# A mixture-of-experts step: gate weights applied at the experts' outputs, and expert rows added to the residual stream by accumulating gather DMAs

### What does this kernel compute?

```python
def moe(h, w_router, b_router, w_gate, w_up, w_down):
    aff = jax.nn.sigmoid(h.astype(f32) @ w_router.astype(f32))
    ...
    _, idx = lax.top_k(jnp.where(in_group, biased, NEG_INF), TOP_K)      # TOP_K = 2 of 16 experts
    w_sel = jnp.take_along_axis(aff, idx, axis=-1)
    w_sel = w_sel / w_sel.sum(-1, keepdims=True)
    gates = jnp.einsum('nk,nke->ne', w_sel, jax.nn.one_hot(idx, N_EXPERTS, dtype=f32))
    a = jnp.einsum('nd,edf->nef', h, w_gate)
    b = jnp.einsum('nd,edf->nef', h, w_up)
    hid = jax.nn.silu(a) * b * gates[..., None].astype(h.dtype)
    return jnp.einsum('nef,efd->nd', hid, w_down)

def post_norm_block(x, mix, w_out, ...):
    h = layer_norm(ALPHA * x + mix @ w_out, ln1_g, ln1_b)                # ALPHA = 2 ** 0.25
    f = moe(h.reshape(-1, D_MODEL), ...).reshape(h.shape)
    return layer_norm(ALPHA * h + f, ln2_g, ln2_b)
```

### What does the change do?

Each row now carries 16 more numbers, its gate weights (HW = 1040), in SBUF and in `x_slots`. VectorE picks the weight of each slot out of the loaded rows, and the two copies out of PSUM multiply by it, so `y_park` holds weighted rows. After the scatters GpSimd multiplies h by ALPHA in place. In stage f each expert row is gathered straight onto that h by an indirect DMA that adds; the second of a tile waits until the first has landed. The diagonals and the matrix products of stage f are gone. ScalarE takes the sum and the sum of squares of each tile, VectorE centres and multiplies by the gain in one pass, and scales and adds the shift in another. The semaphores' declarations, the buffers' places and the overflow loop (weights, and 1/ALPHA on its rows) are left out below.

```diff
+HW = D + E
...
-        xT = sb("xT", [P, KD, TP])
+        rowbuf = sb("rowbuf", [P, NT * HW])
+        xT = rowbuf[:, 0:KD * TP].rearrange("p (k t) -> p k t", k=KD)
...
-        x_slots = nc.dram_tensor("x_slots", (E * CAP + 2 * TP, D), F32).ap()
+        x_slots = nc.dram_tensor("x_slots", (E * CAP + 2 * TP, HW), F32).ap()
...
-            xg = [arena[:, at + D * n:at + D * (n + 1)] for n in range(2)]
-            xr = arena[:, at + 2 * D:at + 3 * D]
...
+            xg = [arena[:, at + HW * n:at + HW * (n + 1)] for n in range(2)]
+            xr = arena[:, at + 2 * HW:at + 3 * HW]
...
+            wcol, wrest = mall[:, at:at + E], mall[:, at + E:at + E + E // 4]
...
-            h_all = xT[:, :, :].rearrange("p k t -> p (k t)").rearrange("p (t d) -> p t d", d=D)
+            h_row = rowbuf[:, :].rearrange("p (t d) -> p t d", d=HW)
+            h_all = h_row[:, :, 0:D]
+            gates_of = h_row[:, :, D:HW]
...
+            junk = [[arena[:, D * (2 * t + n):D * (2 * t + n + 1)] for n in range(2)] for t in range(NT)]
+            TAKEN = ("rest0", 0, 1, "rest1", 2, 3, 4, "rest2", 5, 6, 7, 8, "rest3", 9, 10, 11, 12, 13, 14, 15)
+            taken_no = {w: n + 1 for n, w in enumerate(TAKEN)}
...
                 def load_rows(e):
                     if e >= 2:
                         sp.wait_ge(s_xt, 2 * turn_no(e - 2) + 2)
+                        sp.wait_ge(s_wc, taken_no[e - 2])
                     sp.dma_start(xg[e % 2], x_slots[e * CAP:e * CAP + MAIN, :]).then_inc(s_xg[e % 2], 16)
 
                 def load_rest(g):
                     if g >= 1:
                         sp.wait_ge(s_xt, 2 * (5 * (g - 1)) + 2)
+                        sp.wait_ge(s_wc, taken_no[f"rest{g - 1}"])
                     for n in range(4):
...
-                            last = T.transpose(bank[4 + half][:, k * P:(k + 1) * P], src[:, 4 * half + k::KD], ident[:, :])
+                            last = T.transpose(bank[4 + half][:, k * P:(k + 1) * P], src[:, 4 * half + k:D:KD], ident[:, :])
...
-                for t in range(NT):
-                    s, b = t % SLOTS, t % 4
-                    rows = slice(0, min(P, TOK - t * P))
-                    pe.wait_ge(s_dg, 2 * t + 2)
-                    pe.wait_ge(s_ya[s], 16 * (t // SLOTS + 1))
-                    pe.wait_ge(s_yb[s], 16 * (t // SLOTS + 1))
-                    if t >= 4:
-                        pe.wait_ge(s_sum, t - 3)
-                    for half in range(2):
-                        cols = slice(512 * half, 512 * half + 512)
-                        for c, y in enumerate((ya, yb)):
-                            last = T.matmul(duo[b][rows, cols], dg[t][c][rows, rows], y[s][rows, cols],
-                                            start=(c == 0), stop=(c == 1))
-                    last.then_inc(s_w1, 1)
...
-                def low(no, dst):
+                def low(no, dst, weight, key):
                     act.wait_ge(s_dn, no + 1)
-                    S.copy(dst[:, 0:512], bank[6]).then_inc(s_yA, 1)
+                    act.wait_ge(s_wc, taken_no[key])
+                    S.activation(dst[:, 0:512], bank[6], ACT.Copy, scale=weight).then_inc(s_yA, 1)
...
-                        S.activation(dg[t][c], ident[:, :], ACT.Copy, scale=wsel[:, t, c:c + 1]).then_inc(s_dg, 1)
-                for u in range(NT):
-                    s = u % SLOTS
-                    rows = slice(0, min(P, TOK - u * P))
-                    act.wait_ge(s_var2, u + 1)
-                    S.activation(st2[s][rows, 15:16], st2[s][rows, 14:15], ACT.Sqrt).then_inc(s_std2, 1)
-                    act.wait_ge(s_nb2, u + 1)
-                    S.activation(h_all[rows, u, :], h_all[rows, u, :], ACT.Identity, bias=st2[s][rows, 17:18],
-                                 scale=st2[s][rows, 16:17]).then_inc(s_cen2, 1)
+                def sums(t):
+                    rows = slice(0, min(P, TOK - t * P))
+                    act.wait_ge(s_yb[t], 16)
+                    S.activation(junk[t][0][rows, :], h_all[rows, t, :], ACT.Copy,
+                                 accum_out=st2[t % SLOTS][rows, 0:1]).then_inc(s_p1, 1)
+
+                def squares(t):
+                    rows = slice(0, min(P, TOK - t * P))
+                    act.wait_ge(s_nm, t + 1)
+                    S.activation(junk[t][1][rows, :], h_all[rows, t, :], ACT.Square, bias=st2[t % SLOTS][rows, 1:2],
+                                 accum_out=st2[t % SLOTS][rows, 2:3]).then_inc(s_p2, 1)
+
+                def deviation2(t):
+                    rows = slice(0, min(P, TOK - t * P))
+                    act.wait_ge(s_var2, t + 1)
+                    S.activation(st2[t % SLOTS][rows, 4:5], st2[t % SLOTS][rows, 3:4], ACT.Sqrt).then_inc(s_std2, 1)
+
+                for t in range(NT + 1):
+                    if t < NT:
+                        sums(t)
+                    if t >= 1:
+                        squares(t - 1)
+                        deviation2(t - 1)
...
-                                in_=h_all[0:rows, t, :], in_offset=None).then_inc(s_sct, 16)
+                                in_=h_row[0:rows, t, :], in_offset=None).then_inc(s_sct, 16)
...
+                pool.wait_ge(s_sct, 16 * 2 * NT)
+                for t in range(NT):
+                    G.tensor_scalar(h_all[:, t, :], h_all[:, t, :], ALPHA, None, ALU.mult).then_inc(s_al, 1)
...
-                def gather(t):
-                    s = t % SLOTS
+                def gather(t, c):
                     rows = min(P, TOK - t * P)
-                    if t >= SLOTS:
-                        pool.wait_ge(s_w1, t - SLOTS + 1)
-                    for c, (dst, sm_) in enumerate(((ya, s_ya), (yb, s_yb))):
-                        G.indirect_dma_start(out=dst[s][0:rows, :], out_offset=None, in_=y_park,
-                                             in_offset=bass.IndirectOffsetOnAxis(ap=slot_i[0:rows, t, c:c + 1], axis=0)
-                                             ).then_inc(sm_[s], 16)
+                    if c == 1:
+                        pool.wait_ge(s_ya[t], 16)
+                    G.indirect_dma_start(out=h_all[0:rows, t, :], out_offset=None, in_=y_park,
+                                         in_offset=bass.IndirectOffsetOnAxis(ap=slot_i[0:rows, t, c:c + 1], axis=0),
+                                         compute_op=ALU.add).then_inc((s_ya, s_yb)[c][t], 16)
+
                 for n in range(2):
                     pool.wait_ge(s_yo[n], 16 * E // 2)
                 pool.wait_ge(s_yr, 64 * E // 4)
-                for t in range(SLOTS):
-                    gather(t)
-                pool.wait_ge(s_g2[1], 16)
-                for t in range(NT):
-                    rows = min(P, TOK - t * P)
-                    pool.wait_ge(s_gn2, t + 1)
-                    G.tensor_tensor(h_all[0:rows, t, :], h_all[0:rows, t, :], gb[0:rows, 1, :], ALU.add).then_inc(s_y, 1)
-                    if t + SLOTS < NT:
-                        gather(t + SLOTS)
-
+                pool.wait_ge(s_al, NT)
+                for t in range(NT + 3):
+                    if t < NT:
+                        gather(t, 0)
+                    if t >= 3:
+                        gather(t - 3, 1)
...
+                    tt(scr[:, ts, :, :], sel[:, ts, :, :], inner(wsel[:, ts, :], E), ALU.mult)
+                    tt(gates_of[:, ts, :], scr[:, ts, 0, :], scr[:, ts, 1, :], ALU.add)
...
-                def high(no, dst):
+                def high(no, dst, weight, key):
                     dve.wait_ge(s_dn, no + 1)
-                    V.tensor_copy(dst[:, 512:D], bank[7]).then_inc(s_yD, 1)
-
+                    dve.wait_ge(s_wc, taken_no[key])
+                    V.tensor_scalar(dst[:, 512:D], bank[7], weight, None, ALU.mult).then_inc(s_yD, 1)
+
+                def take(w):
+                    if isinstance(w, int):
+                        dve.wait_ge(s_xg[w % 2], 16 * (w // 2 + 1))
+                        V.tensor_copy(wcol[:, w:w + 1], xg[w % 2][:, D + w:D + w + 1]).then_inc(s_wc, 1)
+                    else:
+                        g = int(w[4:])
+                        dve.wait_ge(s_xr, 64 * (g + 1))
+                        tt(hits4, block4, xr[:, D + 4 * g:D + 4 * g + 4], ALU.mult)
+                        V.tensor_reduce(wrest[:, g:g + 1], hits4, AX, ALU.add).then_inc(s_wc, 1)
+
+                for n in range(4):
+                    chain(V.tensor_reduce(block4[:, n:n + 1], ident[:, REM * n:REM * (n + 1)], AX, ALU.add))
+                for w in TAKEN[0:3]:
+                    take(w)
                 for e in range(E):
                     if e >= 5 and e % 4 == 1:
                         g = (e - 5) // 4
                         if g >= 1:
                             dve.wait_ge(s_yr, 64 * g)
-                        high(out_no(4 * g + 3) + 1, yr)
+                        high(out_no(4 * g + 3) + 1, yr, wrest[:, g:g + 1], f"rest{g}")
                     if e >= 6:
                         dve.wait_ge(s_dn, out_no(4 * ((e - 6) // 4) + 3) + 2)
```

(126 more changed lines are left out.)

1 line of the change is left out of this document (removed).

### What did one profiled run look like?

The page is one execution under the profiler, slowest core; times in us unless marked ns, Lnnn a source line. Parts: engine busy times, 40 slices in busy tenths (PEclk is TensorE's granted clock), DMA queues, the critical chain, the costliest instruction groups (busy, mean ns, idle before and its releaser), DMA issues. The chain is left out here.

```text
span 1155.8 us, 13785 instructions
## 1 busy us (share of the span) xinstructions
PE 946.4 (82%) x5086; PEld 611.5 (53%) x5086; DVE 453.0 (39%) x1305; ACT 306.9 (27%) x598; POOL 161.7 (14%) x198
## 2 busy tenths in 40 slices
PE   2798879974879999999836999799269999999582
PEld 1566554632546655666524445344168778787330
DVE  4768759315034444434620322534710010101066
ACT  3421130522023332423510332242111111111322
POOL 3310300000020110200120010031300000000174
PEclk9898889987889999999977999899669999999886
DMA  9400020011992110300037212135486797977283
GB/s 235 157 37 19 1 77 27 28 42 54 410 425 80 37 58 1 94 1 12 10 112 223 94 41 70 38 146 219 181 279 236 242 353 250 349 251 264 77 334 115
DMA packets 59471, 164.07 MB, mean 142 GB/s; under 512 B 17256, under 2 KB 24463, under 8 KB 53895
## 3 DMA queue, kind: packets, MB, share of 16 engines
q1 hardware_dynamic: 53255, 140.84, 34.7%
q0 software_dynamic: 6144, 22.29, 5.3%
HBM read 108.65 MB, written 54.52 MB: 141 GB/s over the span
## 5 line engine op out<-in xcount | busy, mean ns | idle before, releaser
L1340 PE MATMUL banks<-xT,arena 128*128 128x384 f32 (+1 forms) x384 | 127.4, 488 | 21.1 <-DMA arena<-in_w_in 16.6
L2052 PE MATMUL banks<-arena,mixT 128*128 128x512 f32 x288 | 132.0, 604 | 0.0
L1340 PEld LDWEIGHTS banks<-xT,arena 128*128 128x128 f32 x384 | 73.2, 195 | 73.3 <-DMA arena<-in_w_in 12.4
L2052 PEld LDWEIGHTS banks<-arena,mixT 128*128 128x128 f32 x288 | 53.2, 194 | 58.2 <-issue 58.1
L1459 ACT ACTIVATE arena<-arena,mx 128x128 f32<-128x128 f32 (+8 forms) x72 | 58.5, 813 | 65.6 <-DVE mx L1551 65.1
L2215 PEld LDWEIGHTS banks<-mixT,v_tok 128*128 128x128 f32 x512 | 72.5, 195 | 4.5 <-issue 4.5
L2215 PEld LDWEIGHTS banks<-mixT,arena 128*128 128x128 f32 x512 | 70.4, 190 | 6.8 <-issue 6.8
L2215 PE MATMUL banks<-mixT,v_tok 128*128 128x160 f32 x512 | 73.1, 305 | 0.8 <-ACT mixT L2406 0.8
L2215 PE MATMUL banks<-mixT,arena 128*128 128x160 f32 x512 | 71.7, 300 | 0.8 <-ACT mixT L2406 0.8
L386 PE MATMUL banks<-xT,v_tok 128*128 128x384 f32 x192 | 71.8, 536 | 0.0
L793 PE MATMUL banks<-mixT,xT 128*128 128x512 f32 x144 | 62.8, 595 | 0.5 <-ACT mixT L858 0.5
(11 more groups left out here) (383 smaller groups left out, 1345.1 us busy)
## 6 DMA issues: line engine op xcount, KB each, us to landing
arena<-in_w_down SPq DMA_DIRECT2D x16, 1024.0 KB, 9.5
x_slots<-xT SPq DMA_DIRECT2D x4, 2048.0 KB, 20.7
y_park<-xT SPq DMA_DIRECT2D x4, 2048.0 KB, 38.9
v_tok<-in_w_gate SPq DMA_DIRECT2D x8, 1024.0 KB, 6.5
v_tok<-in_w_up SPq DMA_DIRECT2D x8, 1024.0 KB, 6.5
arena<-in_w_gate SPq DMA_DIRECT2D x8, 1024.0 KB, 5.4
arena<-in_w_up SPq DMA_DIRECT2D x8, 1024.0 KB, 7.7
arena<-x_slots SPq DMA_DIRECT2D x16, 512.0 KB, 5.3
```

What stands on the lines that cost most here:

```text
L1340: last = T.matmul(b[:, 0:cn], w[:, k, :], xT[:, k, c0:c0 + cn], start=(k == 0), stop=(k == KD - 1))
L2052: last = T.matmul(bank[half], mixT[:, k, t * P:(t + 1) * P], w_oh[half][:, k, :], start=(k == 0), stop=(k == KD - 1))
```

### How fast was the old version?

| | before |
|---|---|
| median of three runs | 1155.58 us (1153.72 to 1157.92) |
| profiled execution, its own time | 1157.55 us |
| its span in the profile | 1155.8 us |
| PE busy | 946.4 us (82%) |
| DVE busy | 453.0 us (39%) |
| ACT busy | 306.9 us (27%) |
| POOL busy | 161.7 us (14%) |
| first gather of stage f issued at | 1094.27 us |

### What happened to the run time?

The kernel now needs 1.2% more time.

The changed kernel takes 1169.92 us (median, 1168.36 to 1171.02) against 1155.07 us in the same comparison; the ratio is 1.0124, 95% interval 1.0101 to 1.0147. It is slower by about 14.3 us by this ratio (the two medians alone differ by 14.9).

The account below looks back on a forecast made before the run. The last stage's chain of gathers, products and VectorE was taken as the bound. Lighter compute gives 10 us less, or 5 with adding gathers at twice the time; between these, with half a microsecond more, 6 less: 1149.5 us, range 1142 to 1163.

Parts of the forecast that it names:

- The compute would need less time: Last stage: VectorE about 3.2 us a tile and ScalarE about 3.3 instead of VectorE's 4.33; 10 us less if gathers keep pace.
- An adding DMA takes twice as long, because it must also read its destination: Last stage's gathers: adding was expected to take 2.5 us each instead of 1.25, leaving 5 us less instead of 10.
- 18 gathers take 45 us and the last lands at about 1140: Last stage: at 2.5 us each, 18 adding gathers take 45 us from 1094.3 us, the last landing at about 1140.
- 5.6 us of work and 5 us of storing behind the last landing: End of last stage: the last tile's statistics and two passes (5.6 us) and store (5 us) end the span at about 1151.
- Half a microsecond for choosing and longer rows: Outside the last stage's sum: choosing the weights and carrying longer rows was forecast to add half a microsecond.
- The weights ride on passes that exist: Expert stage: the weights ride on existing passes, in VectorE's idle time; no extra time was put on them.
- The strongest way to the other side: Last stage: adding gathers at 3.1 us take 56 us, last landing 1152, time 1160 us or more; chance of slower 0.30.

### Why was the prediction wrong?

The main cause of the measured loss is that the 18 gathers add as they land. With nothing changed but that they copy, the changed kernel takes 1145.35 us, 0.69% under the kernel before; adding, it is 1.24% over: the adding costs 22.3 us. It takes the DMA engines 2.64 us a gather instead of 1.38 (47.5 us instead of 24.8 for 18), they are full from about 1100 to 1150 us, and the last rows land at about 1153; with copies, in the kernel before, they had landed by about 1124.

The prediction was that the last stage (from the first gather to the end) becomes shorter by 10 us if the gathers keep their pace, and by 5 if they take twice as long; it forecast 1149.5 us, in a range of 1142 to 1163, and the kernel takes 1169.92. The steps that failed are terms of its sum: the last landing (1140 forecast, 1153 measured), the work behind it (10.6 us forecast, 15.6 measured), and, counted in the first through a later start, the half microsecond for all that lies ahead of the stage. With the first two the sum comes to 1168.6 us, the span of the profile, instead of 1151. Point by point:

- *The compute would need less time.* Right, and more so: ScalarE and VectorE were put at 3.3 us a tile and need 2.78, against 4.33 before. With copying gathers the last stage is 14.3 us shorter than before (47.2 us from the first gather to the end, against 61.5), not 10. That the whole kernel is then 8.0 us faster, close to the 10, is luck: the underrated gain and the underrated loss ahead of the stage offset each other.
- *An adding DMA takes twice as long, because it must also read its destination.* The factor was right (1.9). The Trainium skill, "DMA: Bandwidth & Descriptors", section "Rules for kernel authors", says that an accumulating DMA reads its destination and writes it later. The traces agree in so far as the same bytes take nearly twice the engines' time: 201 GB/s at 97% busy from 1098 to 1153 us, against 363 GB/s at 99% busy from 1098 to 1122 us with nothing changed but that the gathers copy. No run shows the reading by itself.
- *"18 gathers take 45 us and the last lands at about 1140".* This term of the sum was mis-sized, and it turned the sign. It doubled 1.25 us, which is GpSimd's issuing pace; the engines' own time is 1.38 us for a copy and 2.64 for an adding gather, so 18 take 47.5 us and not 45 (2.5 us more). It left out that the output stores use the same engines (10.4% of 56 us, 5.8 us) and that data moves only about 2 us after the first issue. And the start was 3.6 us later in the profile. Together these make 13.9 us, and the last gather landed at about 1153.
- *5.6 us of work and 5 us of storing behind the last landing.* The changed kernel needs 15.6 us from 1152.94 to the end. The second rows of the last tiles land close together, so three tiles (the seventh to the ninth) still stand in line there, where one was counted. ScalarE's order adds to it: a tile's second pass stands behind the first pass of the next tile, so the seventh tile, whose first pass ran at 1149.73, got its second only at 1154.00, after the eighth tile's rows had landed. What another order would save was not tried.
- *Half a microsecond for choosing and longer rows.* Far too little: with the last stage of before behind the rest of the change, 7.4 us are lost. Two operations of about 0.2 us in each of four batches, put alone into the kernel before, also cost 7.4 us (ratio 1.0064, 1.0043 to 1.0085); taken out of the change (with the last stage of before in both kernels) they give back 3.5. They stand in VectorE's chain in front of TensorE: the next projection starts 0.5 us later, and in four of five profiled executions with them sixteen operations after that pause took 7.6 to 7.7 us instead of 4.69, because the granted clock had fallen to its lower level. That place makes 3.5 us; where the rest of the 7.4 goes the profiles do not show. This was a cost by latency, and it was priced by busy time.
- *The weights ride on passes that exist.* Right: from the first gate product to the first gather it is 242.8 us before and 239.4 after, in one execution each.
- *The strongest way to the other side* was the right mechanism: adding gathers of 3.1 us that every tile waits for, the last landing at 1152, 1160 us in all. (Its own terms, 56 us from 1094.3 and then 10.6, give 1150 and 1161.) The gathers did not have to be that slow: at 2.64 us, with the stores, the late start and three tiles at the end, the time goes past it.

So 7 to 8 us of the 14.3 come from the last stage, where 22.3 us of adding outweigh what the lighter compute wins (61.5 us down to 47.2, which only by chance is 14.3 too), and 6 to 7 from ahead of it (with the last stage of before behind the rest of the change the kernel is 7.4 us over, 1.28 us of which are a load of ScalarE's table that the kernel before does while it waits). The two profiled executions have 9.2 in the stage and 3.6 ahead of it. What stays open: with the last stage of before and without the two operations the kernel is still 0.34% (0.13 to 0.55) over, 3.9 us; that table load of 1.28 us on the chain and a fall of the clock at the same place (6.38 us for the sixteen operations) are in its profile, but what decides whether the clock falls there was not found. It fell once after a pause of 2.88 us and once held through one of 3.42.

### What carries over to other kernels?

Moving an addition from a compute engine into the DMA is not free: price an adding gather at twice the DMA engines' time of a copy (1.9 here), taken from the queue's share and not from the issuing pace, add every other transfer of the stage, and compare that with what the compute then needs. Here 24.8 us of copies hid behind 39 us of VectorE, and 47.5 us of adding with the stores did not hide behind 25. A small operation in the chain that TensorE waits for is priced by the pause it lengthens and the clock behind it.

### What did the runs show of the hardware?

- An adding indirect gather of rows of 4 KB (mean of sixteen of 128 rows and two of 80) takes 2.64 us of the 16 DMA engines against 1.38 us for a copying one, and GpSimd needs 1.55 us instead of 0.94 to issue it. Neither the issuing nor the order set the end: with all first gathers ahead of all second ones all 18 were issued by 1130.4 us and the last still landed at about 1151, so the transfers did.
- Issuing all first gathers ahead of all second ones, so that no second one has to wait, shifted the first tile from 16.9 to 31.0 us after the first gather and the kernel's time hardly at all (1167.28 us against 1169.92, with overlapping intervals).
- A pause of TensorE of 2.9 to 3.4 us in the projection was followed by half clock in some executions and by full clock in others (fallen after 2.88 and 3.41 us, held after 2.88 and 3.42). In one pair of executions half a microsecond more on VectorE's chain came with 3 us more on TensorE.
